# Moving the gathered experts' rows to other partitions in the expert stage of a hybrid layer on eight cores

### Which function is being tuned?

```python
sc = einsum('thcd,hckd->thck', (hf @ wq).reshape(t, 8, 2, 128), subkeys)
v1, i1 = top_k(sc[:, :, 0], 16); v2, i2 = top_k(sc[:, :, 1], 16)
top_s, pos = top_k(all sums v1 + v2, 16)             # per token and head
eidx = (i1 * 128 + i2)[pos]                          # (tokens, 8 heads * 16)
gates = softmax(top_s)
act = gelu(einsum('td,tkd->tk', x, u_tab[eidx])) * gates
out = einsum('tk,tkd->td', act, v_tab[eidx])
```

### What does the change do?

From tile 4 on, in four groups of tiles (4 to 7, 8 to 15, 16 to 23, 24 to 31), the distinct rows of a group are numbered in order, tile by tile, the count running on from group to group. A row's number modulo 128 gives its partition through the fixed list `slot_of`. VectorE finds what is kept (`keep`), TensorE counts (`count_kept`), VectorE makes 128 x 128 selection matrices (`slots`), TensorE moves the expert numbers with them (`move_numbers`), VectorE writes `wanted` (`wanted_rows`). Gates are summed by row, with the tokens as columns (`add_gates`), and moved with the same matrices (`move_gates`). The lead of the `u` gathers goes from 14 to 16 tiles, the first tile whose copies VectorE shares from 12 to 14, and the two products that spread the norms' gains stand earlier. Cut to its core:

```diff
-LEAD = 14
+LEAD = 16
 IDS_AFTER = 4
-SHARED = 12
-PLACES_AFTER = 8
+SHARED = 14
+PLACES_AFTER = 9
 TOKENS = 8
 ROWS = [("u", n) for n in range(LEAD)]
 for _n in range(TILES):
@@ -83,6 +83,18 @@
     if LEAD + _n < TILES:
         ROWS.append(("u", LEAD + _n))
 ITEMS = [*range(IDS_AFTER + 1), "ids", *range(IDS_AFTER + 1, TILES)]
+NATURAL = 4
+PLACED = [(0, NATURAL, 8), (0, 8, TOP), (1, 0, 8), (1, 8, TOP)]
+WIDEST = 8
+def rows_group(n):
+    if n < NATURAL:
+        return 0
+    return 1 + [s * TOP + lo <= n < s * TOP + hi for s, lo, hi in PLACED].index(True)
...
-        sums_t = part(uq, 1536, NC // 2 * P, "p (s a) -> p s a", a=P)
+                   part(ids, 2048, TOKENS * P, "p (t a) -> p t a", a=P))
+        gates_at = part(ids, 3072, TILES * TO, "p (m t) -> p m t", t=TO)
+        before, slot_of = part(y_own, 0, P), part(y_own, P, P)
+        so_far = part(q_own, 0, TOP * TOP, "p (k j) -> p k j", j=TOP)
+        products = part(skip[:, :, :].rearrange("p h t -> p (h t)"), 0, WIDEST * WIDEST)
...
+        rank_u = sb("rank_u", [P, len(PLACED), WIDEST], U32)
+        to_slot = [part(bias[:, :, :].rearrange("p g s -> p (g s)"), 0, 4 * P, "p (k a) -> p k a", a=P),
+                   part(hops[:, :, :].rearrange("p a n -> p (a n)"), 0, 8 * P, "p (k a) -> p k a", a=P),
+                   part(uq, 0, 8 * P, "p (k a) -> p k a", a=P), part(ids, 0, 8 * P, "p (k a) -> p k a", a=P)]
...
+        PLACED_BANKS = (5, 7, 5, 5)
+        ranks_at = lambda g, n: ps[:, PLACED_BANKS[g], g * WIDEST:g * WIDEST + n]
+        moved_at = lambda g, k, n: ps[:, PLACED_BANKS[g], P + g * WIDEST + k:P + g * WIDEST + k + n]
...
+            pool.iota(slot_of, [[8, 2], [64, 2], [1, 8], [16, 4]], base=0, channel_multiplier=0,
+                      allow_small_or_imprecise_dtypes=True).then_inc(places_ready, 1)
             for m, (table, n) in enumerate(ROWS):
                 slot = SLABS + m
                 free_slot(pool, slot)
@@ -397,7 +430,7 @@
                     pool.wait_ge(eidx_ready, 1)
                     at = eidx[:, 0, n:n + 1]
                 else:
-                    pool.wait_ge(rows_ready, n // 8 + 1)
+                    pool.wait_ge(rows_ready, rows_group(n) + 1)
                     at = wanted[:, n // TOP, n % TOP:n % TOP + 1]
...
             def copy_sums(bank):
                 act.wait_ge(sums_ready, 2 * bank + 2)
-                act.activation(sums_t[:, 4 * bank:4 * bank + 4, :], ps[:, 4 + bank, :].rearrange("p (s a) -> p s a", a=P),
-                               ACT.Copy).then_inc(sums_copied, 1)
...
                     t = chunk * TOKENS + i
-                    j, slot = t % J, t // J
-                    last = pe.matmul(ps[j * TO:(j + 1) * TO, 4 + slot // 4, slot % 4 * P:(slot % 4 + 1) * P],
-                                     hot_gate[:, t, :], hot_row[chunk % 2][:, i, :], start=True, stop=True)
+                    last = pe.matmul(ps[:, 4 + t // 16, t % 16 * TILES:(t % 16 + 1) * TILES],
+                                     hot_row[chunk % 2][:, i, :], hot_gate[:, t, :], start=True, stop=True)
                 last.then_inc(sums_ready, 1)
-            def turn_sums():
-                for slot in range(NC // 2):
-                    if slot % 4 == 0:
-                        pe.wait_ge(sums_copied, slot // 4 + 1)
-                    last = pe.transpose(ps[:, 4 + slot // 4, slot % 4 * P:(slot % 4 + 1) * P], sums_t[:, slot, :], ident)
+            def move_gates():
+                pe.wait_ge(sums_copied, 2)
+                for m in range(TILES):
+                    if m < NATURAL:
+                        to = ident
+                    else:
+                        g = rows_group(m) - 1
+                        to = to_slot[g][:, m - PLACED[g][0] * TOP - PLACED[g][1], :]
+                    last = pe.matmul(ps[:, 4 + m // 16, m % 16 * TO:(m % 16 + 1) * TO], to, gates_at[:, m, :],
+                                     start=True, stop=True)
                 last.then_inc(sums_turned, 1)
+            def count_kept(g):
+                n = PLACED[g][2] - PLACED[g][1]
+                pe.wait_ge(kept_ready, g + 1)
+                pe.matmul(ranks_at(g, n), before, kept[g][:, 1:n + 1], start=True, stop=False)
+                pe.matmul(ranks_at(g, n), ones[:, :], earlier[g][:, 0:n], start=False, stop=True).then_inc(rank_ready, 1)
+            def move_numbers(g):
+                pe.wait_ge(slots_ready, g + 1)
+                for k in range(PLACED[g][2] - PLACED[g][1]):
+                    last = pe.matmul(moved_at(g, k, 1), to_slot[g][:, k, :], lack[g][:, k:k + 1], start=True, stop=True)
+                last.then_inc(moved_ready, 1)
...
+            peer_queries(1, range(3, 5))
+            count_kept(0)
+            peer_queries(1, range(5, 6))
+            move_numbers(0)
+            peer_queries(1, range(6, NC // 2 - 1))
             pe.wait_ge(ids_by_act, 2)
             pe.wait_ge(ids_by_dve, 2)
             turn_rows(0, 0)
+            count_kept(1)
+            move_numbers(1)
             peer_queries(1, range(NC // 2 - 1, NC // 2))
             peer_products(1)
             pe.wait_ge(psc_copied, 2)
@@ -1015,19 +1075,26 @@
                     continue
                 if item:
                     turn_rows(at, item)
+                    if item == 7:
+                        move_numbers(2)
                     dot_parts(where[item - 1], item - 1)
                 if item >= 2:
                     turn_parts(item - 2)
-                if item == PLACES_AFTER:
+                if item == 6:
+                    count_kept(2)
+                elif item == PLACES_AFTER:
+                    count_kept(3)
                     places_by_token()
-                elif item == PLACES_AFTER + 2:
+                elif item == PLACES_AFTER + 1:
+                    move_numbers(3)
+                elif item == PLACES_AFTER + 3:
                     add_gates(0)
                     add_gates(1)
-                elif item == PLACES_AFTER + 3:
+                elif item == PLACES_AFTER + 4:
                     add_gates(2)
                     add_gates(3)
-                elif item == PLACES_AFTER + 4:
-                    turn_sums()
+                elif item == PLACES_AFTER + 5:
+                    move_gates()
...
-            def first_places(stage, between=None):
-                for half in range(2):
-                    if half and between is not None:
-                        between()
-                    ks = slice(8 * half, 8 * half + 8)
-                    seen = (stage * TOP + 8 * half + 8) * P
-                    link(dve.max_index(first[:, stage, ks], eidf[:, stage, ks], ids[:, 0:seen]))
-                    link(dve.tensor_copy(firstf[:, stage, ks], first[:, stage, ks]))
-                    at = stage * TOP + 8 * half
-                    link(dve.tensor_tensor(again[:, stage, ks], firstf[:, stage, ks], place[:, at:at + 8], ALU.not_equal))
-                    dve.scalar_tensor_tensor(out=wanted[:, stage, ks], in0=again[:, stage, ks], scalar=float(EXPERTS),
-                                             in1=eidf[:, stage, ks], op0=ALU.mult, op1=ALU.add).then_inc(rows_ready, 1)
+            def search(stage, half):
+                ks = slice(8 * half, 8 * half + 8)
+                seen = (stage * TOP + 8 * half + 8) * P
+                link(dve.max_index(first[:, stage, ks], eidf[:, stage, ks], ids[:, 0:seen]))
+                link(dve.tensor_copy(firstf[:, stage, ks], first[:, stage, ks]))
+            def keep(g):
+                stage, lo, hi = PLACED[g]
+                n, at = hi - lo, stage * TOP + lo
+                if g:
+                    chained(dve.tensor_reduce(kept[g][:, 0:1], kept[g - 1][:, 0:PLACED[g - 1][2] - PLACED[g - 1][1] + 1],
+                                              AX_X, ALU.add))
+                link(dve.tensor_tensor(kept[g][:, 1:n + 1], firstf[:, stage, lo:hi], place[:, at:at + n], ALU.is_equal))
+                chained(dve.scalar_tensor_tensor(out=lack[g][:, 0:n], in0=eidf[:, stage, lo:hi], scalar=-float(EXPERTS),
+                                                 in1=kept[g][:, 1:n + 1], op0=ALU.add, op1=ALU.mult))
+                square = products[:, 0:n * n].rearrange("p (k j) -> p k j", j=n)
+                link(dve.tensor_tensor(square, kept[g][:, 0:n].unsqueeze(1).broadcast_to([P, n, n]),
+                                       so_far[:, 0:n, 0:n], ALU.mult))
+                dve.tensor_reduce(earlier[g][:, 0:n], square, AX_X, ALU.add).then_inc(kept_ready, 1)
+            def natural():
+                link(dve.tensor_tensor(again[:, 0, 0:NATURAL], firstf[:, 0, 0:NATURAL], place[:, 0:NATURAL], ALU.not_equal))
+                dve.scalar_tensor_tensor(out=wanted[:, 0, 0:NATURAL], in0=again[:, 0, 0:NATURAL], scalar=float(EXPERTS),
+                                         in1=eidf[:, 0, 0:NATURAL], op0=ALU.mult, op1=ALU.add).then_inc(rows_ready, 1)
+            def slots(g):
+                n = PLACED[g][2] - PLACED[g][1]
```

(119 more changed lines are left out.)

### What did one profiled run look like?

The page is one execution under the profiler, slowest core; times in us unless marked ns, Lnnn a source line. Parts: engine busy times, 40 slices in busy tenths (PEclk is TensorE's granted clock), DMA queues, the critical chain, the costliest instruction groups (busy, mean ns, idle before and its releaser), DMA issues.

```text
span 445.3 us, 8987 instructions; the slowest of 8 cores (435.2 to 445.3 us)
## 1 busy us (share of the span) xinstructions
PE 382.2 (86%) x3864; PEld 260.6 (59%) x3864; DVE 152.5 (34%) x348; ACT 106.8 (24%) x216; POOL 68.9 (15%) x79
## 2 busy tenths in 40 slices
PE   5899999999999999957675782898989999999574
PEld 5689777777854667841222241787766667665021
DVE  1735335222545222210202550736733333333001
ACT  2201300300045320000001211577733323334000
POOL 0003100000000000000000246104215444442000
PEclk9795999999999999977567586799999999999889
DMA  7999999999999999999999999999999999999941
GB/s 200 305 339 325 327 336 333 335 339 342 335 326 344 333 339 331 333 336 324 330 334 340 336 321 340 339 330 327 341 328 329 329 340 330 342 331 298 339 208 36
DMA packets 22030, 141.71 MB, mean 318 GB/s; under 512 B 3845, under 2 KB 4399, under 8 KB 5171
## 3 DMA queue, kind: packets, MB, share of 16 engines
q1 hardware_dynamic: 12190, 82.66, 55.9%
q0 software_dynamic: 9504, 57.32, 38.4%
q10 hardware_dynamic: 296, 1.14, 0.8%
HBM read 150.90 MB, written 0.27 MB: 339 GB/s over the span
## 4 chain that ended last, share of the span: by engine, by line
PE 68%; DMA 20%; DVE 5%; issue 2%; ACT 2%; another core or an unknown queue 1%; SPq 0%; DVEq 0%; POOLq 0%; ACTq 0%
PE ps L605 16%; PE ps L937 13%; DMA ring<-in_weights 8%; DMA ring<-in_v_tab,wanted 7%; PE ps L949 7%; PE ps L592 5%; PE ps L995 4%; PE ps L840 3%; PE ps L818 3%; PE ps L659 3%; DMA ring<-in_u_tab,eidx 3%; DMA ring<-in_x_t 2%; PE ps L861 2%; PE ps L958 2%
## 5 line engine op out<-in xcount | busy, mean ns | idle before, releaser
L605 PE MATMUL ps<-xg,ring 128*128 128x256 f32 x320 | 74.4, 392 | 5.2 <-DMA ring<-in_weights 3.9
L605 PEld LDWEIGHTS ps<-xg,ring 128*128 128x128 f32 x320 | 61.6, 195 | 17.8 <-DMA ring<-in_weights 4.1
L937 PEld LDWEIGHTS ps<-consts,ring 128*128 128x128 f32 x512 | 56.7, 144 | 23.8 <-issue 18.4
L937 PE MATMUL ps<-consts,ring 128*128 128x128 f32 x512 | 66.6, 282 | 4.1 <-issue 1.5
L995 PE MATMUL ps<-ring,vx 128*32 128x512 f32 x256 | 36.8, 650 | 10.4 <-DMA ring<-in_v_tab,wanted 9.3
L402 POOL DMA_INDIRECT ring<-in_v_tab,wanted x32 | 31.9, 996 | 46.0 <-PE ps L937 20.5
L592 PE MATMUL ps<-ring,uq 128*32 128x256 f32 x256 | 23.6, 521 | 12.7 <-DMA ring<-in_weights 10.2
L402 POOL DMA_INDIRECT ring<-in_u_tab,wanted x28 | 27.7, 990 | 43.4 <-PE ps L937 20.2
L543 ACT ACTIVATE vx<-ps 128x512 f32<-128x512 f32 x44 | 24.7, 601 | 26.4 <-PE ps L937 25.2
L543 ACT ACTIVATE conv<-ps 128x512 f32<-128x512 f32 x44 | 25.0, 598 | 18.1 <-PE ps L937 17.9
L388 POOL IOTA rs_row<- 128x128 f32 x1 | 0.2, 232 | 169.7 <-DVE uq L1304 169.7
(11 more groups left out here) (245 smaller groups left out, 433.1 us busy)
## 6 DMA issues: line engine op xcount, KB each, us to landing
ring<-in_weights SPq DMA_DIRECT2D x76, 1024.0 KB, 30.1
ring<-in_x_t SPq DMA_DIRECT2D x4, 512.0 KB, 10.8
conv<-in_subkeys ACTq DMA_DIRECT2D x1, 1024.0 KB, 11.6
ring<-in_v_tab,wanted POOLq DMA_INDIRECT x32
ring<-in_u_tab,wanted POOLq DMA_INDIRECT x28
consts<-in_consts_in SPq DMA_DIRECT2D x1, 424.0 KB, 16.4
hops<-scratch_bias POOLq DMA_DIRECT2D x8, 32.0 KB, 7.6
out<-vx SPq DMA_DIRECT2D x2, 128.0 KB, 1.8
```

Of the source, the lines that this page charges most:

```text
L605: last = pe.matmul(ps[:, m % 2, 0:W], ring[:, n % RING, c * P:(c + 1) * P], xg[:, c, :], start=(c == 0), stop=(c == NC - 1))
L937: last = pe.transpose(ps[:, turn_bank(4 * at + q), i * P:(i + 1) * P], ring[:, (SLABS + m) % RING, c * P:(c + 1) * P], ident)
```

### What were the times without the change?

| what | value |
| --- | --- |
| time, median of 3 runs | 442.45 us (442.37 to 443.21) |
| profiled execution | 447.19 us, its longest span 445.3 us (core 2) |
| spans of cores 0 to 7 | 436.4, 443.3, 445.3, 435.2, 442.4, 440.4, 438.5, 439.7 us |
| granted clock of cores 0 to 7 | 0.899 to 0.921 |
| TensorE, VectorE, ScalarE, GpSimd busy | 86%, 34%, 24%, 15% |
| all DMA | 141.71 MB, mean 318 GB/s |
| GpSimd's queue (software_dynamic), 64 gathers | 9504 packets, 57.32 MB |
| chain that ended last | TensorE 68%, DMA 20% |

### What was expected?

Row traffic, with DMA engines ending unevenly, was taken to set the end: 442.45 - 8.5 (even end) + 3 (later supply) + 0.5 (new TensorE products) = 437.5 us, range 432.5 to 443.

### Did it help?

New time over old: 1.0394, so slower.

The changed kernel took 460.79 us (median of 6 runs, 458.12 to 467.07), the kernel before 443.03 us beside it. The ratio is 1.0394, with a 95% interval of 1.0339 to 1.0448. It is slower by 17.8 us (15.0 to 19.8 by the interval).

A forecast was written before the change was run, and what follows sets the result against it.

The forecast's parts named there:

- The even deal gives 8.5 us: End of row traffic: same bytes dealt evenly to partitions, last row lands near 430.2 instead of 438.7 us.
- The new TensorE products cost 7 us and charge nothing at the end: TensorE: about 60 more weight loads at 0.12 us, 7 us in all; nothing or 0.5 us charged at the end.
- TensorE's lead over the rows at 405 us: Late in the kernel: TensorE is ahead of the rows by 405 us, so its 7 us of new products are absorbed.
- The later supply costs 3 us: Gather of u tile 16, at 302.63 us: about 6 us later, stock may run dry, 3 us charged.
- the way to the other side: Tiles 16 to 23: TensorE reaches the move late, queue empty over 10 us, 445 us; slower by over 0.2%: 0.13.
- The lead of 16: Ahead of the gather of u tile 16: 17 gathers instead of 19, each about 2.7 us of traffic.

### Why was the prediction wrong?

437.5 us was forecast, 460.79 us was measured. The main cause is TensorE's new work on the gates. With the gates alone done in the old way the changed kernel takes 445.25 us, 15.5 us less; with the new gate work alone put into the kernel before, that takes 452.64 us, 9.3 us more. Counting and moving the row numbers, with the new lead and the later gathers, cost 7.5 us by themselves (3.5 to 9.0 us by the ratio's interval), and the even deal gave 5.6 us back on top of that. What a part costs depends on what else is in: the gates cost 15.5 us with the rows moved, 13.6 us with the rows left in place and 9.3 us on the kernel before; the even deal gave 5.6 us with the old gate work, 3.6 us, not clear of the noise, with the new, and 2.7 us on the kernel before.

**The even deal gives 8.5 us: right mechanism, three times too large.** The forecast took the even end at what the DMA engines still moved after 424 us. The uneven end was real, and with an even pattern of left-out rows on the kernel before it shrank, but for 2.7 us (2.1 to 4.1). The 8.5 us were read from the slowest core of one execution that took 447.19 us, 4.7 us over the median; its DMA share still fell through 0.69, 0.40 and 0.11 from 424 us on, while cores 0 and 3 of the same execution had spans of 436.4 and 435.2 us. So the tail of the worst core of one execution was too large a measure of what the time could gain.

**The new TensorE products cost 7 us and charge nothing at the end: this step failed, in size and in place.** They were priced as 60 products at the 0.12 us of a transpose. A float32 product is two loads and two products in the records, and the 28 that move numbers and the 32 that move gates took 0.27 to 0.29 us each on average. The sums of gates had no price in the forecast, as their number did not change; but with weights of 128 columns 32 records take 3.49 us, where 32 with weights of 32 columns took 1.01 us. Of the sums of gates in the changed kernel, core 5 (duration min/median/max, start, form), and below it in the kernel before:

```profile
L1012 PEld LDWEIGHTS ps<-uq,seg x32: 192/192/245, 329.5 to 339.4; 128*128 128x128 f32 x32
L1012 PE MATMUL ps<-uq,seg x32: 195/276/276, 329.7 to 339.5; 128*128 128x32 f32 x32
```

```profile
L977 PEld LDWEIGHTS ps<-seg,uq x32: 106/110/110, 303.8 to 308.2; 128*32 128x32 f32 x32
L977 PE MATMUL ps<-seg,uq x32: 272/273/297, 303.8 to 308.3; 128*32 128x128 f32 x32
```

Exchanging weights and moving data looks neutral in arithmetic; here it turned loads of 110 ns into loads of 192 ns, and gave up four outputs side by side on the partitions; no run separates the two. The Trainium skill, "TensorE: Matmul & The Clock Gate", section "LDWEIGHTS (loading the stationary operand)", says that a load's time goes with its columns; these two groups agree in the direction. The sums: gates added 3.93 + 3.49 us for 2 x 1.01, gates moved 8.69 us for 1.09, row numbers moved 8.1 us for nothing (pieces of 1.07, 3.58, 1.73 and 1.68 us). That is 21 us where 7 were forecast, 13 of them for the gates.

And the place: the forecast let TensorE's lead over the rows at 405 us absorb them. But they stand before the first v sum (the first product of gathered `v` rows with their weights). Until it has run, every gathered v tile keeps its ring slot, and the queue can only be refilled by `u` tiles that TensorE turns. On core 5 the stretch from the first sum of gates to the first v sum took 28.2 us in the changed kernel, 12.5 us with the old gate work in it, and 13.8 us before. In that stretch the queue ran empty: a DMA share of 0.27 from 340 to 360 us in the changed kernel, 0.91 with the old gate work in it, and 0.10 and 0.02 in the two windows from 333 to 341 us in the kernel before with the new gate work alone. The first v sum as a whole moved from 317.57 to 358.04 us; the other 26 us of that lie ahead of the gate work, where the numbers are moved, the rows of tile 16 come late, and the change has put the gate work two tiles further back.

After that the rows and TensorE ended close together. On cores 2 to 5 of the changed kernel TensorE stood in the chain of waits up to the end; on cores 0, 1, 6 and 7 the chain ended in a gather of 18 to 21 us. In the kernel before all eight cores waited for a late v gather (25 to 37 us from issue to landing) near the end of the chain; with the new gate work alone put into it, six of them still had one of 24 to 30 us there. The rows still set the end, and it came later, after a queue that had stood empty. The slack of a later stretch does not pay for work in an earlier one when that work hands out the slots.

**The later supply costs 3 us: right in kind, too small.** The gather of u tile 16 was forecast 6 us later, as it needs the moved numbers, and left 14.0 us later on core 5 (303.30 against 289.31 us); the hole in the DMA share at 300 us was worth 4.6 us there. Counting and moving alone, with rows left in place and the old gate work, cost 7.5 us. This was also the way to the other side that the forecast named (TensorE late with the numbers of tiles 16 to 23), with a queue empty for over 10 us and 445 us; it is real, but not the main one.

**The lead of 16.** The forecast counted it only as two gathers fewer in stock. With lead, shared copies and gate work put back to 14, 12 and 8 the changed kernel took 463.70 us, no less: the first v sum came 5.9 us sooner on core 5, with two more tiles of 4.2 us of TensorE's work behind it. So the lead is not what costs.

Left open: what part of the 7.5 us is the wait for the numbers and what the 8.1 us of products that move them, as no run separates them; and why the new gate work alone lengthened cores 4 to 7 (the slowest of them took 438.3 to 442.3 us before and 450.4 to 452.9 us with it) far more than cores 0 to 3 (439.7 to 442.6 us before and 439.3 to 447.0 us with it).

### What carries over to other kernels?

Price new products by rows of the same form (type, weight columns, number), and see whether an output can keep its narrow weights. Then ask for each engine not whether it has slack at the end, but whether the work stands before something that hands back buffers; a ring with tiles that are loaded long before use turns a delay on a compute engine into an empty queue. Size a gain from an uneven end by what each core takes over several runs, not by the slowest core of one execution.

### What did the runs show of the hardware?

The granted clock fell while the trace has TensorE busy without a gap. Core 5 of the changed kernel, during the move of the gates (first two lines) and the transposes behind it:

```profile
344.60:349.00 4.40, 4.40 (x43) 4.40 (x41) 0.00 (x0) 0.48 (x2) 0.54 (x1) 1.00 0.54 186
349.00:353.30 4.30, 4.30 (x26) 4.30 (x26) 0.00 (x0) 0.00 (x0) 0.00 (x0) 0.59 0.00 0
353.30:357.00 3.70, 3.70 (x29) 3.39 (x31) 0.88 (x2) 1.19 (x2) 0.00 (x0) 0.55 0.02 4
```

The share of full speed goes from 1.00 to 0.59 and 0.55, close to the lower level of 1.2 GHz, and the 16 transposes behind take 3.45 us instead of the 1.93 us of the same transposes before. The kernel before with the new gate work alone shows the same at the same work (1.00, 0.65, 0.50); in the changed kernel with the old gate work the clock stays at 1.00 from 320 to 360 us. So here products with weights of 128 columns and 32 columns streamed cost more than their own time: at the lower clock the transposes behind them took another 1.5 us.

The end of the row traffic became short when rows were dealt by running number. On core 5 of the changed kernel the DMA share was 0.99 from 438 to 442 us and 0.08 in the next 4 us; with counting and moving alone and the rows left in place it was 0.82, 0.38 and 0.11 in the three windows of 4 us from 426 us on. The Trainium skill, "DMA: Bandwidth & Descriptors", section "The descriptor swizzle", gives the engine of a partition, for a transfer to all 128, as 8 times its bit 6 plus its bits 2 to 4. By that rule the list `slot_of` puts any 16 numbers in a row, from a multiple of 16 on, on 16 different engines. The short end agrees with it; the trace shows no single engine, so that the rule holds for these gathers is not shown.
